# Merge's transposes and chunk 4 ahead of the keys' transposes in the attention blocks of a hybrid diffusion layer

**Profiler page.** How to read it: one execution, slowest core, us unless ns; L and a number is a source line. 1 busy time by engine, 2 the same in 40 slices (tenths; PEclk the granted TensorE clock), 3 DMA queues, 4 the chain that set the end, 5 groups by cost and what they waited for, 6 DMA issues and landing times.

```text
span 1976.8 us, 32836 instructions; the slowest of 8 cores (1952.7 to 1976.8 us)
## 1 busy us (share of the span) xinstructions
PE 1765.4 (89%) x11644; PEld 950.1 (48%) x11846; DVE 936.6 (47%) x1703; ACT 793.0 (40%) x1344; POOL 68.4 (3%) x81
## 2 busy tenths in 40 slices
PE   3777798898988888888769999999999999999998
PEld 1334465566555555555444444444444444444443
DVE  1257666676576677777753333232333333333222
ACT  1235767775767778777762101010110101011010
POOL 1200100000000000000110000000000000000000
PEclk8888999998998999999979999999999999999999
DMA  8752523222134111111979030201103021120201
GB/s 249 261 142 69 123 100 101 89 88 100 66 89 99 68 68 68 60 44 44 181 152 224 10 117 12 97 32 64 65 1 118 11 89 40 54 75 1 85 1 65
DMA packets 70687, 169.03 MB, mean 86 GB/s; under 512 B 5504, under 2 KB 34816, under 8 KB 69504
## 3 DMA queue, kind: packets, MB, share of 16 engines
q1 hardware_dynamic: 51968, 144.04, 21.1%
q0 software_dynamic: 18560, 22.87, 7.7%
HBM read 156.21 MB, written 33.55 MB: 96 GB/s over the span
## 4 chain that ended last, share of the span: by engine, by line
PE 66%; ACT 10%; issue 9%; DVE 8%; DMA 5%; SPq 1%; ACTq 0%; DVEq 0%
PE p_po L912 15%; PE p_pss L894 15%; PE p_pss L889 15%; ACT t_P L1099 5%; PE p_fb L736 5%; PE p_fb L701 4%; PE p_pss L820 3%; PE p_fb L671 3%; DMA t_stage<-w_mod 3%; PE p_po L840 2%; DMA t_xin<-xs_scratch 1%; ACT t_raw L975 1%; DVE t_qk_bf L1174 1%; PE p_pss L816 1%; PE p_pss L660 1%
## 5 line engine op out<-in xcount | busy, mean ns | idle before, releaser
L1099 ACT ACTIVATE t_P<-p_pss 128x1024 bf16<-128x1024 f32 x378 | 381.0, 1017 | 165.7 <-PE p_pss L820 112.9
L1114 ACT ACTIVATE t_sg<-p_pss 128x512 f32<-128x512 f32 x176 | 105.1, 597 | 780.4 <-PE p_pss L889 765.0
L894 PE MATMUL p_pss<-t_xn2T,t_wu 128*128 128x512 bf16 x1379 | 331.6, 380 | 5.8 <-DVE t_actT L1440 4.2
L889 PE MATMUL p_pss<-t_xn2T,t_wg 128*128 128x512 bf16 x1376 | 329.6, 379 | 1.7
L1440 DVE TENSOR_TENSOR t_actT<-p_pss,t_sg 128x512 bf16<-128x512 f32 x176 | 121.8, 692 | 410.2 <-PE p_pss L894 403.6
L912 PE MATMUL p_po<-t_wd,t_actT 128*128 128x512 bf16 x1381 | 303.8, 379 | 1.4
L701 PE MATMUL p_fb<-t_w_in_bf,t_xnT 128*128 128x512 bf16 (+1 forms) x1091 | 249.6, 362 | 29.6 <-DVE t_kTb L1197 20.9
L894 PEld LDWEIGHTS p_pss<-t_xn2T,t_wu 128*128 128x128 bf16 x1408 | 138.0, 98 | 171.5 <-issue 6.4
L912 PEld LDWEIGHTS p_po<-t_wd,t_actT 128*128 128x128 bf16 x1408 | 137.7, 98 | 166.2
L889 PEld LDWEIGHTS p_pss<-t_xn2T,t_wg 128*128 128x128 bf16 x1408 | 136.5, 98 | 159.0
L701 PEld LDWEIGHTS p_fb<-t_w_in_bf,t_xnT 128*128 128x128 bf16 x1168 | 106.7, 99 | 116.8 <-issue 38.5
(11 more groups left out here) (146 smaller groups left out, 1693.9 us busy)
## 6 DMA issues: line engine op xcount, KB each, us to landing
t_stage<-w_mod SPq DMA_DIRECT2D x24, 1024.0 KB, 11.2
t_xt<-x SPq DMA_DIRECT2D x32, 512.0 KB, 4.6
t_xres<-x SPq DMA_DIRECT2D x32, 512.0 KB, 3.4
xs_scratch<-t_xres SPq DMA_DIRECT2D x32, 512.0 KB, 3.1
t_xin<-xs_scratch SPq DMA_DIRECT2D x32, 512.0 KB, 4.4
t_xrs<-xs_scratch SPq DMA_DIRECT2D x32, 512.0 KB, 3.6
out<-t_xrs SPq DMA_DIRECT2D x32, 512.0 KB, 2.6
t_wf<-w_in SPq DMA_DIRECT2D x8, 1152.0 KB, 17.2
```

Of the source, the lines that this page charges most:

```text
L889: mm = e.matmul(pg[J % 2], wg[g][:, k, jj * 128:(jj + 1) * 128], xn2T[blk % 2][:, k, :], start=(k == 0), stop=(k == 7))
L894: mm = e.matmul(pu[J % 2], wu[g][:, k, jj * 128:(jj + 1) * 128], xn2T[blk % 2][:, k, :], start=(k == 0), stop=(k == 7))
L1099: e.activation(P[:, G % RP, :], pss[G % 2][:], AF.Exp).then_inc(s_P, 1)
L1114: e.activation(sg[:], pg[J % 2], AF.Silu).then_inc(s_sg, 1)
```

**Starting point.**

- time before, median of 3: 1979.66 us (1977.59 to 1981.86)
- profiled execution: 1978.38 us, span of its slowest core 1976.8 us
- spans of the 8 cores: 1952.7 to 1976.8 us
- busy over the span: PE 1765.4, DVE 936.6, ACT 793.0, POOL 68.4 us
- 250 to 560 us (attention, with the slabs): PE 280.22, DVE 201.79, ACT 210.65 us busy of 310; granted clock 0.96
- 560 to 980 us (attention, later blocks): PE 355.32, DVE 297.96, ACT 320.32 us busy of 420; granted clock 0.98
- 980 to 1976 us (FFN): PE 964.06, DVE 320.51, ACT 152.70 us busy of 996; granted clock 0.99

**Reference program.**

```python
def reference(x, c, ctx, c_ctx, w_mod, ...):
    mod = (jax.nn.silu(c) @ w_mod[l] + b_mod[l])[:, None, :]
    sh1, sc1, g1, sh2, sc2, g2 = jnp.split(mod, N_MOD, axis=-1)
    h = _modulate(_rms_norm(x, norm1_g[l]), sh1, sc1)
    q_a, k_a, v_a, q_b, k_b, v_b = _in_proj(h, w_in[l])       # 2304 columns
    ...
    q_a = _axial_rope(_rms_norm(q_a, qn_a[l]), row_pos, col_pos)
    k_a = _axial_rope(_rms_norm(k_a, kn_a[l]), row_pos, col_pos)
    q_b, k_b = _rms_norm(q_b, qn_b[l]), _rms_norm(k_b, kn_b[l])
    ...
    o_a = _window_gqa_latent(q_a, k_a, v_a, k_ac, v_ac, sink_a[l])   # |i-j| <= 128
    o_b = _neighbourhood_latent(q_b, k_b, v_b, k_bc, v_bc, rpb_b[l]) # 8 x 16 window
    x_new = x + g1 * _merge(o_a, o_b, on_a[l], on_b[l], w_out[l])
    h2 = _modulate(_rms_norm(x_new, norm2_g[l]), sh2, sc2)
    x_new = x_new + g2 * _swiglu(h2, w_gate[l], w_up[l], w_down[l])
```

**Change tried.** On TensorE the fills of an iteration after chunk 3 were: keys' transposes, slab, merge's transposes (mT), chunk 4. From iteration 7 on they are now: merge's transposes, chunk 4, keys' transposes, slab. Up to iteration 6 the keys' transposes keep their place, and merge's transposes and chunk 4 stand ahead of the slab (which starts in iteration 8). VectorE evicts mT in the step in which it evicted the keys, and does rope_add and divide_a behind it; it evicts the keys (from iteration 7 on) and the slab two steps later, together with what was there. ScalarE's eviction of chunk 4 goes one step earlier. No instruction is added or removed.

```diff
--- before.py
+++ after.py
@@ -206,16 +206,18 @@
             uses += [("queries", x - 1)]
         if LAG <= x < NX:
             uses += [("chunk", x, 3)]
-        if 0 <= x - 1 < NX:
+        if 0 <= x - 1 < NX and it <= LAG:
+            uses += [("keys", x - 1)]
+        if 0 <= m < NT:
+            uses += [("mT", m)]
+        if x < NX:
+            uses += [("chunk", x, 4)]
+        if 0 <= x - 1 < NX and it > LAG:
             uses += [("keys", x - 1)]
         if 8 <= it < 20:
             uses += [("slab", it + 8)]
         if it == 16:
             uses += [("columns",)]
-        if 0 <= m < NT:
-            uses += [("mT", m)]
-        if x < NX:
-            uses += [("chunk", x, 4)]
         if it % 2 and it < NX - 1:
             uses += [("xnT", (it + 1) // 2, 0)]
         if it > NX:
@@ -774,9 +776,19 @@
                 yield
                 if it >= LAG:
                     yield from chunk(x, 3) if x < NX else idle(2)
-                if 0 <= xq < NX:
-                    key_transposes(xq)
-                yield
+                if it <= LAG:
+                    if 0 <= xq < NX:
+                        key_transposes(xq)
+                    yield
+                if 0 <= m < NT:
+                    merge_transposes(m)
+                yield
+                yield from chunk(x, 4) if x < NX else idle(2)
+
+                if it > LAG:
+                    if 0 <= xq < NX:
+                        key_transposes(xq)
+                    yield
                 if 8 <= it < 20:
                     yield from late_slab(it + 8)
                 if it == 16:
@@ -784,10 +796,6 @@
                     pe.wait_ge(s_eM, 8)
                     columns(stage[2], bank)
                     yield
-                if 0 <= m < NT:
-                    merge_transposes(m)
-                yield
-                yield from chunk(x, 4) if x < NX else idle(2)
                 if it % 2 and it < NX - 1:
                     xn_transposes((it + 1) // 2, 0)
                     yield
@@ -1044,11 +1052,11 @@
                 if nb > 2:
                     bias_exp(_version(n), 2)
                 yield
+                if x < NX:
+                    take_chunk(x, 4)
                 if nb > 3:
                     bias_exp(_version(n), 3)
                 yield
-                if x < NX:
-                    take_chunk(x, 4)
                 if att:
                     o_square_a(n)
                 yield
@@ -1336,20 +1344,22 @@
                 if it == NX + 2:
                     x2_norm(NORM2[it][1])
                 yield
+                if 0 <= xq < NX and it <= LAG:
+                    take_keys(xq)
+                if 0 <= m < NT:
+                    take_mT(m)
+                if x < NX:
+                    rope_add(x)
                 if 0 <= n < NT:
                     divide_a(n)
-                if 0 <= xq < NX:
+                yield
+                yield
+                if 0 <= xq < NX and it > LAG:
                     take_keys(xq)
-                if x < NX:
-                    rope_add(x)
                 if 8 <= it < 20:
                     take_late(it + 8)
                 if it == 16:
                     late_columns()
-                yield
-                if 0 <= m < NT:
-                    take_mT(m)
-                yield
                 if it % 2 and it < NX - 1:
                     take_xnT((it + 1) // 2, 0)
                 if it == NX + 2:
```

**After the run.** Run time went down by 0.66%.

The kernel after takes 1965.85 us (median; 1965.42 to 1969.29), 0.9934 of the time before (95% interval 0.9914 to 0.9953), some 13 us less. The profiled execution took 1965.42 us; its cores span 1955.9 to 1963.6 us, where those of before spanned 1952.7 to 1976.8. Some executions of the kernels took 2 to 14% longer at a lower granted clock on one or both dies; all times and ratios here leave these out.

What follows compares the result with a forecast made beforehand. The prediction took TensorE to bound the kernel, with gains only from its idle time in attention. It summed -18 (keys' wait) + 4 (given back) + 2 (slab blocks) = -12 us, to 1967 us, range 1956 to 1979.

Steps and rivals of the forecast that it cites:

- the direction given the most weight: Whole kernel: faster, at a chance of 0.74, against 0.16 for within 0.2% and 0.10 for slower.
- two losses: Late attention blocks: 4 us given back; slab blocks: a loss of 2 us.
- TensorE bounds attention, and only its idle time can be won.: Later attention blocks: TensorE is busy 355 of 420 us, so gains come only from its idle time between fills.
- The keys' wait of 18 us goes nearly whole.: Late blocks without slabs that still project: chunk 4's 18.3 us in 14 waits for the keys' eviction nearly all go.
- 4 us are given back in the late blocks.: Late blocks: 4 us lost to merge's transposes coming too early and the output projection following ScalarE's chunk 4 copy.
- The step that had the output projection wait for ScalarE's copy of chunk 4: Output projection: follows that copy with only the keys between; it waited 2.0 us before, and the copy comes one step earlier.
- Merge's transposes come too early, but their stall lies inside the old one.: Some blocks: merge's transposes would stall to about 734.2 for the merge half, mostly inside the old wait, which ended at 735.78.
- left those 8.7 us with chunk 4: Late blocks: the 8.7 us merge's transposes waited for ScalarE's chunk 3 copy stay, as chunk 4 now stands there.
- The slab blocks lose 2 us, as the wait for chunk 3's copy moves from the slab to chunk 4.: Slab blocks: 18.7 us of waiting moves to chunk 4, the slab gets a second ScalarE wait; no gain, 2 us lost.

**Why the time fell, and where the prediction was right or wrong.**

Below, the slab stretch is iterations 8 to 19 and the late stretch iterations 20 to 33, each from its first scores product to that of the stretch behind it, as the mean of the eight cores unless a core is named. The granted clock is the share of 2.4 GHz that TensorE had.

**The main cause** is that chunk 4's matmuls no longer wait for VectorE to evict the keys' transposes: 18.3 us in 14 waits in 560 to 980 us before (16.9 on a core whose trace misses no record), none there after. The cause of the wait was that VectorE did divide_a, three small instructions that with their gaps last 1.47 us, ahead of an eviction on which TensorE stood. With only that order turned round in the kernel before, the kernel took 0.9904 of its time (95% interval 0.9857 to 0.995), the wait fell from 16.9 to 2.5 us, and the late stretch went from 359.3 to 347.1 us. The whole change took 0.9934 (0.9914 to 0.9953) and has 344.7 us there. The new order of fills with divide_a left in front gave 0.9967 and 350.4 us. The eviction's place on VectorE is thus enough by itself, the order of fills is worth about half by itself, and together they give no more than one.

**The forecast** was 1967 us, from 1979.66 (less 12 this is 1967.7); 1965.85 was measured, inside the range of 1956 to 1979 and in the direction given the most weight. Its mechanism was right in the late blocks, but its terms were less good than its sum: that the number came so close is luck in part, since two losses were put too small and a gain that it did not name made up for them.

- *TensorE bounds attention, and only its idle time can be won.* Right: in the late stretch busy time was 307.7 us before and 308.0 after, on two cores whose clock stayed full there, and the idle time fell from 48 to 36 us. From the start of the last attention block to the end, which is nearly all FFN, the mean of the cores is 959.2 us before and 959.6 after. The Trainium skill, page "Perfetto Trace Analysis" section "Optimization Strategy", advises to find the gaps on the most contended engine and to make what they wait for start sooner or end faster; the trace agrees, since an eviction that started 1.47 us sooner did so.
- *The keys' wait of 18 us goes nearly whole.* The wait did; the gain did not. Where the granted clock was 1.00 throughout, the late stretch shrank by 11.2 us (355.9 to 344.7).
- *4 us are given back in the late blocks.* Too little: the wait of 16.9 us less the gain of 11.2 leaves some 6 us given back. The values waited 9.0 us for the bias product instead of 1.7, because ScalarE now copies chunk 4 ahead of an exp: with the copy put back, alone and in the late blocks, they waited 2.6 instead of 6.9 us on one core. The step that had the output projection wait for ScalarE's copy of chunk 4 read the bank wrongly: in blocks with transposes of x, those sit between the keys and the output projection, so that the projection takes the keys' own bank and waits 6.0 us for VectorE, not for ScalarE.
- *Merge's transposes come too early, but their stall lies inside the old one.* Right: they waited 8.4 us for the merge half in place of 8.7 us for ScalarE's copy of chunk 3. The same paragraph also left those 8.7 us with chunk 4, which now stands behind that copy; chunk 4 waited only 0.6 us for it. In one block the copy ended at 652.47 us, and chunk 4 began at 652.59 without a wait, behind merge's transposes (651.38) and a scores product.
- *The slab blocks lose 2 us, as the wait for chunk 3's copy moves from the slab to chunk 4.* Right in sign, and the term most off: they lost 5.8 us (353.0 to 358.8). The slab's wait of 23.4 us for that copy became four waits of 40.2 us together, of which chunk 4 has only 5.2; merge's transposes have 15.4, for the merge half. The clock hid part of the loss: it was 0.957 to 0.976 in these blocks before and 0.986 on every core after, and against the 350.1 us of the best core of before the loss is 8.7 us. With the old order kept in those blocks alone they took 353.3 us, and the kernel 0.9917 of the time before. With the new order in those blocks and iteration 7 alone the kernel's time did not change (1.0002), since half of the loss came back in the first two blocks, 2.9 us shorter, and the rest lies within the interval (0.9984 to 1.0019).
- *What the sum left out: the granted clock.* Seven of eight cores of before had late blocks with a granted clock of 0.94 or less that took 1.6 to 2.1 us more than the same block at 1.00; on average the late stretch took 359.3 us, against 355.9 on the one core without such a block. In the kernel after no core has one. These 3.4 us, and cores that end closer together (1955.9 to 1963.6 us instead of 1952.7 to 1976.8), made up for what the terms had too favourable. The prediction names neither.

In one sum, mean of the cores: -11.2 us (late, waits) - 3.4 (late, clock) + 5.8 (slab) = -8.8, against 834.0 to 825.1 measured for attention. In the two profiled executions the mean core became 8.0 us shorter and the slowest 13.2; the rest of the 13 us is the narrower spread.

What stays open: why the clock falls on some cores and not on others at the same waits. It fell behind a pair of waits of 1.44 and 1.81 us, but with VectorE's order alone turned round, where chunk 4 waited only 0.42 us, 18 late blocks were at 0.94 (all six blocks with transposes of x on one core, none on another). With the new fills such blocks were rarer: in one profiled execution each, none on any core in the whole change, with the late blocks alone changed, or with divide_a first, but one on each of three cores with ScalarE's copy put back. The mechanism wasn't shown. Open too is why the slab stretch was 3.8 us shorter with VectorE's order alone turned round.

**What to carry to other kernels.**

When TensorE waits for the eviction of a bank, look first at what the evicting engine does ahead of it: work that nobody waits for yet can go behind, and that one move may give what a new order of fills gives; here it did so without the loss in the slab blocks. Before a fill is moved, write down for each parity of the iteration which fill held its bank last and which engine empties it. And judge a reorder stretch by stretch: here one order gained 14.6 us in one kind of block and lost 5.8 in the other.

**What the runs showed of the hardware that was not expected.**

The granted clock can fall behind waits of less than 2 us. In a block of 28.70 us the clock was 0.94 of 2.4 GHz on average, and seven matmuls of 512 columns took 2.93 us behind waits of 1.44 and 2.02 us (1.81 where no record is missing), against 1.67 us at the full level; between 669.5 and 672.5 us the granted clock was 0.50, the lower of the two levels, 1.2 GHz. One such fall cost 1.7 us (28.70 against 27.03), as much as many of the waits themselves. The Trainium skill, page "TensorE: Matmul & The Clock Gate", section "A second HAM failure mode: psum-queue depth-cycling", describes a kernel whose cycling through PSUM banks leaves short idle gaps between groups of matmuls, at which the clock swings between its two levels; the rows of before agree with that, but the same pair of waits also passed without a fall, on the same core in the block from 760.32 us and on core 7 in all six late blocks that have it.
